# A decoder trunk on one core: six rounded products of the output gate move from one gap of a round to a later one

### Which function is being tuned?

```python
def rwkv7_time_mix(r, k, v, p_w, p_a, p_g, w0, w2, a0, a2, g2, k_k, k_a, r_k, g_lnx, b_lnx, w_ob):
    ...
    g = jax.nn.sigmoid(p_g) @ g2
    ...
    _, y = lax.scan(step, state0, xs)
    ...
    bonus = jnp.sum(r_h * k_h * r_k.astype(jnp.float32), -1, keepdims=True) * v_h
    y = y + bonus.reshape(B, S, D_R)
    return (y * g).astype(r.dtype) @ w_ob
```

### What was edited?

The gate's products become a function of their own, `out_gate`. It is put at the front of gap 9, ahead of the dense piece; the bonus sum stays in gap 8.

```diff
-LOGITS, Y_BACK, BONUS, PROBS, SQUARES, VALUES = 3, 7, 8, 11, 12, 13
+LOGITS, Y_BACK, BONUS, OUT_GATE, PROBS, SQUARES, VALUES = 3, 7, 8, 9, 11, 12, 13
...
                 pe.matmul(bank(6), C["bones"], flat(tmp), start=True, stop=True).then_inc(*pe_bonus.inc(r, "bonus"))
+
+            def out_gate(r):
+
+                l, g = divmod(r, GROUPS)
                 pe.wait_ge(*dve_lora(l, "w1"))
                 for b in range(GB):
                     c = slice((GB * g + b) * P, (GB * g + b) * P + P)
...
                     gaps[BONUS].append(lambda: bonus(r0 + g))
+                    gaps[OUT_GATE].insert(0, lambda: out_gate(r0 + g))
                     gaps[PROBS].append(lambda: att_probs(l, g))
```

### Where does the old version spend its time?

How to read it: one execution, slowest core, us unless ns; L and a number is a source line. 1 busy time by engine, 2 the same in 40 slices (tenths; PEclk the granted TensorE clock), 3 DMA queues, 4 the chain that set the end, 5 groups by cost and what they waited for, 6 DMA issues and landing times.

```text
span 1139.8 us, 29793 instructions
## 1 busy us (share of the span) xinstructions
PE 1112.4 (98%) x12544; PEld 1013.9 (89%) x12544; DVE 815.5 (72%) x1483; ACT 567.9 (50%) x984; POOL 54.8 (5%) x49
## 2 busy tenths in 40 slices
PE   7999999999999999999999999999999999999996
PEld 7978889888898899998898888888988988999985
DVE  2678777768576887784557886868785778777745
ACT  3653555545454465563246445555463545555531
POOL 0000000000000100000010000000000000000000
PEclk9999999999999999999999999999999999999998
DMA  7433131322375456556464322222223745555651
GB/s 278 163 111 117 62 104 64 98 76 86 123 248 185 155 196 187 187 186 204 155 224 133 127 86 89 74 92 82 80 76 136 254 148 203 188 190 190 205 190 56
DMA packets 45516, 165.44 MB, mean 145 GB/s; under 512 B 5168, under 2 KB 5424, under 8 KB 45136
## 3 DMA queue, kind: packets, MB, share of 16 engines
q1 hardware_dynamic: 42736, 154.03, 40.9%
q0 software_dynamic: 1504, 7.47, 2.1%
q10 hardware_dynamic: 1152, 2.10, 0.6%
HBM read 160.44 MB, written 3.15 MB: 144 GB/s over the span
## 4 chain that ended last, share of the span: by engine, by line
PE 85%; DVE 10%; ACT 2%; POOL 1%; issue 1%; DMA 1%; DVEq 0%; SPq 0%; ACTq 0%
PE ps L740 22%; PE ps L741 20%; PE ps L742 19%; PE ps L897 10%; PE ps L1055 3%; PE ps L715 2%; PE ps L1109 1%; POOL g L678 1%; DVE ring_r L1653 1%; PE ps L1125 1%; DMA ring<-stream_dram 1%; PE ps L857 1%; PE ps L838 1%; PE ps L778 1%; PE ps L909 1%
## 5 line engine op out<-in xcount | busy, mean ns | idle before, releaser
L740 PE MATMUL ps<-x_tok_r,mid_hi 128*128 128x256 f32 x576 | 175.7, 305 | 0.5 <-DVE ring_r L1653 0.5
L742 PE MATMUL ps<-x_tok_r,ring_r 128*128 128x256 f32 x576 | 162.2, 282 | 0.0
L741 PE MATMUL ps<-yb_hi,mid_hi 128*128 128x256 f32 x576 | 162.1, 281 | 0.0
L740 PEld LDWEIGHTS ps<-x_tok_r,mid_hi 128*128 128x128 f32 x576 | 108.6, 189 | 9.4 <-issue 1.4
L1653 DVE TENSOR_TENSOR ring_r<-ring,mid_hi 128x1024 fp32r<-128x1024 f32 x80 | 96.9, 1211 | 19.5 <-ACT mid_hi L1251 19.2
L1251 ACT CAST mid_hi<-ring 128x1024 fp32r<-128x1024 f32 x80 | 83.8, 1048 | 52.0 <-PE ps L742 41.9
L741 PEld LDWEIGHTS ps<-yb_hi,mid_hi 128*128 128x128 f32 x576 | 108.9, 189 | 0.7 <-issue 0.7
L742 PEld LDWEIGHTS ps<-x_tok_r,ring_r 128*128 128x128 f32 x576 | 108.9, 189 | 0.0
L1901 DVE TENSOR_TENSOR rs_ks_r<-ring,tha_kkn_r 128x1024 fp32r<-128x1024 f32 x44 | 53.9, 1224 | 20.8 <-ACT tha_kkn_r L1303 20.8
L1901 DVE TENSOR_TENSOR w_lo<-ring,w_hi 128x1024 fp32r<-128x1024 f32 x42 | 51.4, 1225 | 21.0 <-ACT w_hi L1303 20.9
L1901 DVE TENSOR_TENSOR X_Y_r<-ring,arc_r 128x1024 fp32r<-128x1024 f32 x42 | 51.3, 1221 | 20.6 <-ACT arc_r L1303 20.6
(11 more groups left out here) (477 smaller groups left out, 3382.8 us busy)
## 6 DMA issues: line engine op xcount, KB each, us to landing
ring<-stream_dram SPq DMA_DIRECT2D x281, 512.0 KB, 3.4
lora_w<-lora_dram POOLq DMA_DIRECT2D x2, 1536.0 KB, 7.0
W_bt<-rpar_dram POOLq DMA_DIRECT2D x4, 512.0 KB, 4.9
kt_V<-rpar_dram POOLq DMA_DIRECT2D x4, 512.0 KB, 7.4
x_tok<-x_dram SPq DMA_DIRECT2D x2, 512.0 KB, 4.1
v_saved_dram<-vs_dC ACTq DMA_DIRECT2D x4, 256.0 KB, 3.9
x_tok<-x_dram SPq DMA_DIRECT2D x1, 1024.0 KB, 5.0
vf<-v_saved_dram ACTq DMA_DIRECT2D x4, 256.0 KB, 3.3
```

Source lines behind the costliest of these rows:

```text
L740: pe.matmul(dst, lh, rh, start=start, stop=False)
L741: pe.matmul(dst, lh, rl, start=False, stop=False)
L742: return pe.matmul(dst, ll, rh, start=False, stop=stop)
```

### How fast was the old version?

| | before |
|---|---|
| median of three runs | 1144.06 us (1141.47 to 1145.29) |
| the profiled execution's own time | 1142.29 us |
| its span | 1139.8 us |
| granted TensorE clock, mean | 0.996 |
| TensorE busy | 1112.4 us, 98% |
| VectorE busy | 815.5 us, 72% |
| ScalarE busy | 567.9 us, 50% |
| chain that ended last | TensorE 85%, VectorE 10%, ScalarE 2% |

### What was predicted before the run?

TensorE, busy 98% of the span, was taken as the bound. Losses of 4.2 and 0.8 us sum to 5.0, less about 0.8 for later waits: 1148.2 us forecast, range 1142.5 to 1150.5.

### What happened to the run time?

New time over old: 1.0037, so close to no change.

| | before | after |
|---|---|---|
| median | 1143.41 us (1141.38 to 1145.29, 10 runs) | 1147.71 us (1144.95 to 1148.64, 10 runs) |
| ratio, 95% interval | | 1.0037 [1.0024, 1.0051] |
| the profiled execution's own time | 1142.29 us | 1148.39 us |
| its span | 1139.8 us | 1146.2 us |
| granted TensorE clock, mean | 0.996 | 0.997 |

What follows compares the result with a forecast made beforehand.

Steps and rivals of the forecast that it cites:

- cover is lost and `XW` cannot start earlier: Ahead of XW: without the six products TensorE waits for ScalarE's late copy of W; XW not before about 226.2 us.
- six rounds lose 0.70 us each: All rounds but the first of a layer: the dense piece starts 6 x 0.12 = 0.70 us later, 4.2 us together.
- the first round of each layer loses 0.4 us: There the copy ends earlier, so XW can come 0.3 us earlier; loss 0.4 us, twice, 0.8 us together.
- later waits of TensorE on VectorE: Later waits, place not given, said to absorb some of the loss: about 0.8 us off the sum.
- the saved switches between rounded and full products: Around the six gate products: one entry and one exit less, about 0.09 us each, but inside the new wait, earning nothing.
- the way to the other side: At XW: the copy of W follows TensorE's pace, no wait opens, only switches count; about 1142.5 us.

### Why was the prediction right, and where a step of it was off?

The main cause: in the old place, between the halves of W, the six gate products filled time in which TensorE would otherwise have had to wait for ScalarE. The first half of the `XW` products needs ScalarE's copy of W, and ScalarE makes that copy only after four exponentials of the attention. With the products moved behind that half, TensorE waits 0.57 us for the copy in six rounds and 0.26 us in the first round of each layer, and runs the products afterwards at their full 6 x 0.12 = 0.70 us. The kernel went from 1143.41 to 1147.71 us, ratio 1.0037 [1.0024, 1.0051]. With ScalarE's copy taken from behind the last two exponentials the changed kernel took 1143.57 us, ratio 1.0000 [0.9985, 1.0014] to the kernel before: the slowdown is this wait. The same move in the kernel before changed nothing that the time can show (0.9997 [0.9982, 1.0011]).

In what follows a period is the time from the bonus sum of one round to that of the next, and the dense piece is the work behind the first half of `XW`. Point by point:

- The prediction said that cover is lost and `XW` cannot start earlier: right. From the bonus sum to `XW` it is 2.29 us before and 2.29 us after (226.20 - 223.91, and 227.08 - 224.79 in the trace after). With four of the six products left out of the old place no time was gained (1.0002 [0.9992, 1.0012]). Left out of the new place, they bring 0.47 us a round by the trace; the time fell as well (ratio 1.0018 [1.0003, 1.0033] to the kernel before, against 1.0037 [1.0024, 1.0051] with all six), though these two intervals overlap.
- It said that six rounds lose 0.70 us each: right. From the bonus sum to the second product of the dense piece it is 3.12 us before and 3.82 after, and the same 0.70 us stands in every second, third and fourth round. The rest of the period, 52.58 us in the third round, is the same in both.
- It said that the first round of each layer loses 0.4 us: a little small. Up to the second product of the dense piece both lose 0.48 us (3.06 to 3.54): `XW` comes 0.28 us earlier, not 0.3, and not all of that is kept. The whole periods grew by 0.55 and 0.24 us, but what parts them is not the change: the longer one holds a halt of TensorE of 0.23 us in the changed kernel, the shorter one a halt of 0.44 us in the kernel before, both with nothing in the profile that releases them.
- It summed 5.0 us and took off 0.8 us for later waits of TensorE on VectorE that would absorb part. This is the step that was off: nothing later in a period gave any of it back. By the rows the change costs 6 x 0.70 + 2 x 0.48 = 5.2 us in the eight rounds. The measured 4.3 us has an interval of 2.7 to 5.8 us (0.24% and 0.51% of 1143.4), so it fits the sum with the deduction and the one without; that it came out within 0.2 us of the forecast growth (4.1 us, 1148.2 less the 1144.06 us of the three runs of before that were at hand) is in part luck. What lies outside these rounds differs from one execution to the next by more than such a deduction: from the second dense product of the first layer's fourth round to the second layer's first bonus sum it took 393.35 us in the kernel before and 391.76 us in the same kernel with the early copy.
- It said that the saved switches between rounded and full products lie inside the new wait: it was right that they earn nothing, the reason was not, as there was nothing to save. The prediction read 0.09 us between the last rounded product and the first full one as a price of the switch, added as much for the entry and held 1.5 us to be the best case. In the trace, the stretch from the bonus sum to the second half of W shrank from 1.74 to 1.04 us, exactly by the products' 0.70 us, with no wait there. With the wait out of the way in both placements, the second dense product starts 3.06 us after the bonus sum with one entry and one exit less, and 3.04 us with them. From the bonus sum (full, 128 rows) straight to the W products (full, 64 rows) costs as much as the two boundaries through the rounded products did. So the way to the other side, 1142.5 us, was not open.
- ScalarE's wait of 1.40 us for the gate looks alarming in the trace and was not foreseen. It is harmless: the gate's copy starts 0.78 us later behind the bonus sum than before (3.90 against 3.12 us), and the rest of the period is still 52.58 us.

How the wait could be read ahead of the run: in the trace of before, TensorE was never marked idle there, because the copy ended at 226.15 and `XW` started at 226.20. A wait that is just covered leaves no mark on the waiting engine; here it showed on the releasing one, in an end that lies 0.05 us ahead of the next start. The cover was not quite whole: with the copy made earlier in the kernel before, a period became 0.08 us shorter. TensorE's busy share is no help: it was 98% before and 97% after, and its busy time even rose by 1.2 us. The Trainium skill, in Perfetto Trace Analysis, section Identifying the Most-Contended Engine, calls the busy share of matmuls a poor measure of the distance to the roofline, since they are pipelined. This trace agrees: 0.70 us was added to a period with the same products in it, and 0.12 us of that was counted as busy.

ScalarE did not take the copy ahead of the exponentials by itself: the products of W had long ended, yet the copy started at 226.66, right behind the last readout of the exponentials at 226.57, in program order. The Trainium skill, in TensorE: Matmul & The Clock Gate, section Architectural detail: the array is 16× 32×32, not 1× 128×128, says that ScalarE and VectorE work their queues strictly in order; the trace of the changed kernel agrees, with this copy behind the last readout in all eight rounds.

### What carries over to other kernels?

Before moving filler out of a gap, look at what the next dependent instruction waits for, and compare the end of its releaser with its start: if they nearly touch, the filler may be free where it stands, and cost its full length in a place where the engine would not have waited, as here. Test it by leaving part of the filler out: if the time does not fall, it was cover. Do not count a gap between two kinds of products as a price of the switch until a trace shows the stretch without it.

### What did the runs show of the hardware?

Each of the six profiled executions holds one halt of TensorE that nothing in the profile releases. In three it is long and ahead of a product of a transpose: 1.40 us at 267.8, 1.60 us at 268.7 and 1.11 us at 831.5. In the other three it is short: 0.44, 0.23 and 0.17 us. The first, in the changed kernel with the early copy, in the waits of TensorE:

```profile
PE ps L913 <- issue: 1.4, 1, 1.4
```

The period with it is 56.92 us against 55.63. The halt of 1.60 us, in the kernel before with two gate products, cost more than its own length: the period is 58.76 us against 55.72. From 270.3 us on, shortly behind the halt, the granted clock was at the lower level of 1.2 GHz (0.50 of full speed) for 3.4 us; in the kernel before this round ran at 2.4 GHz throughout. A stretch of it (third from the end, the granted clock as a share of full speed):

```profile
270.70:271.70 1.00, 1.00 (x4) 0.81 (x4) 1.00 (x2) 0.73 (x1) 0.00 (x0) 0.50 0.00 0
```

After the halts of 1.40 and 1.11 us the clock stayed at 2.4 GHz. The same fall stands near 380 us, behind a wait of TensorE of 2.1 us for VectorE, in five of the six executions; the changed kernel with two gate products has the wait and no fall.

A halt of this size is about a third of the effect that was studied here, and neither halts nor clock falls stand at the same places in every execution: two single profiles cannot be compared by their spans, only by the periods that hold neither. The cause of the halts was not tried.
